# Folding the mixer's output gains into the output weights on GpSimd, with a new order of work in the mixer

**Trace summary.** One profiled execution on the slowest core, in us unless ns is written; L12 is line 12 of the kernel. 1 busy time (PEld: TensorE's weight loads), 2 busy tenths in 40 slices (PEclk: granted clock), 3 DMA queues, 4 the chain that ended last, 5 costly groups with the idle time before them and its releaser, 6 DMA issues.

```text
span 841.3 us, 15771 instructions; the slowest of 8 cores (833.8 to 841.3 us)
## 1 busy us (share of the span) xinstructions
PE 771.6 (92%) x4822; PEld 439.8 (52%) x4822; DVE 575.3 (68%) x1007; ACT 517.1 (61%) x995; POOL 241.2 (29%) x303
## 2 busy tenths in 40 slices
PE   1979899898977987999999999999999999999995
PEld 0334444444444544666666444467777677644442
DVE  3579999999997786888888211178888888821111
ACT  3189898898887898677777211176776766721111
POOL 3200203004031233455554200034444444410000
PEclk9979999999998999999999999999999999999998
DMA  7992253433564767878775663334344343204333
GB/s 184 173 216 66 76 138 90 119 82 102 111 128 103 149 107 121 188 126 138 134 132 101 139 124 51 50 51 71 56 77 68 60 77 65 38 16 67 51 51 50
DMA packets 31747, 83.00 MB, mean 99 GB/s; under 512 B 11952, under 2 KB 12720, under 8 KB 30768
## 3 DMA queue, kind: packets, MB, share of 16 engines
q0 software_dynamic: 15216, 56.14, 41.0%
q1 hardware_dynamic: 16448, 25.85, 9.9%
HBM read 99.67 MB, written 20.62 MB: 143 GB/s over the span
## 4 chain that ended last, share of the span: by engine, by line
PE 70%; DVE 9%; issue 8%; DMA 6%; ACT 5%; POOL 1%; DVEq 0%; ACTq 0%; SPq 0%; POOLq 0%
PE ps L1002 36%; PE ps L1036 21%; PE ps L662 5%; PE ps L742 3%; DMA sb_xio<-x 3%; PE ps L1006 3%; DMA sb_r<-w_in 2%; DMA h<-sb_hn2T 2%; DVE sb_arena L1731 1%; DVE sb_arena L1560 1%; DVE sb_arena L1633 1%; PE ps L673 1%; DVE sb_xio L1739 1%; DVE sb_sm L1583 1%; DVE sb_hn2T L1578 1%
## 5 line engine op out<-in xcount | busy, mean ns | idle before, releaser
L1002 PE MATMUL ps<-sb_hn2T,sb_xio 128*128 128x343 bf16 (+1 forms) x2304 | 350.8, 311 | 5.2 <-DVE sb_arena L2025 3.1
L2025 DVE SCALAR_TENSOR_TENSOR sb_arena<-ps,sb_cst,sb_arena 128x341 f32<-128x341 f32 (+2 forms) x576 | 303.5, 591 | 53.5 <-ACT sb_arena L1486 53.4
L1002 PEld LDWEIGHTS ps<-sb_hn2T,sb_xio 128*128 128x128 bf16 x2304 | 222.5, 98 | 117.5 <-issue 6.8
L1486 ACT ACTIVATE sb_arena<-ps,sb_cst 128x341 f32<-128x341 f32 (+2 forms) x288 | 186.4, 654 | 76.8 <-PE ps L1002 51.2
L512 POOL TENSOR_TENSOR sb_arena<-sb_arena 128x342 bf16<-128x342 f32 x144 | 131.2, 915 | 203.5 <-ACT sb_arena L1460 173.1
L1036 PE MATMUL ps<-sb_r,sb_arena 128*128 128x512 bf16 x816 | 176.4, 379 | 0.0
L1036 PEld LDWEIGHTS ps<-sb_r,sb_arena 128*128 128x128 bf16 x816 | 79.8, 98 | 95.9
L2051 DVE SCALAR_TENSOR_TENSOR sb_bc<-ps,sb_smf,sb_bc 128x1024 f32<-128x1024 f32 x17 | 21.8, 1284 | 155.4 <-ACT sb_smf L1513 155.4
L1508 ACT ACTIVATE sb_xio<-ps 128x1024 bf16<-128x1024 f32 x17 | 17.4, 1024 | 142.8 <-PE ps L1036 142.8
L662 PE MATMUL ps<-sb_arena,sb_r 128*128 128x512 bf16 (+1 forms) x480 | 99.3, 363 | 2.6 <-DVE sb_arena L1571 1.5
L1460 ACT ACTIVATE sb_arena<-sb_arena 128x342 f32<-128x342 f32 x144 | 70.9, 496 | 2.5 <-DVE sb_arena L2025 2.4
(11 more groups left out here) (120 smaller groups left out, 638.7 us busy)
## 6 DMA issues: line engine op xcount, KB each, us to landing
sb_xio<-w_up POOLq DMA_DIRECT2D x48, 512.0 KB, 5.8
sb_xio<-x SPq DMA_DIRECT2D x17, 512.0 KB, 7.6
sb_xio<-x POOLq DMA_DIRECT2D x17, 512.0 KB, 6.1
y<-sb_xio SPq DMA_DIRECT2D x17, 512.0 KB, 3.7
y<-sb_bc POOLq DMA_DIRECT2D x17, 512.0 KB, 5.4
sb_r<-w_down POOLq DMA_DIRECT2D x12, 512.0 KB, 7.5
sb_r<-w_in POOLq DMA_DIRECT2D x4, 1024.0 KB, 19.3
h<-sb_hn2T SPq DMA_DIRECT2D x9, 256.0 KB, 3.3
```

The lines of the kernel that those rows point to most:

```text
L1002: m = pe.matmul(bk[:, 0:n + 2], lhsT=wup[j % 3][:, kt, hb * 128:(hb + 1) * 128], rhs=hn2T[:, kt, t0:t0 + n + 2], start=(kt == 0), stop=(kt ...
L1486: act.activation(out=acc[:, 0:nq], in_=B[BANK[u] + i][:, 0:nq], func=AF.Identity, scale=C("wcf", 1, cc * 3), bias=C("bcf", 1, cc)).then_in ...
L2025: dve.scalar_tensor_tensor(out=acc[:, 0:nq], in0=bk[:, tap:tap + nq], scalar=C("wcf", 1, cc * 3 + tap), in1=acc[:, 0:nq], op0=ALU.mult, op ...
```

**Starting point.**

| quantity | value |
|---|---|
| time, median of 3 runs | 842.08 us (841.73 to 842.36) |
| the profiled execution's own time | 842.36 us |
| its span on the slowest core (core 6) | 841.3 us; the eight cores 833.8 to 841.3 |
| TensorE matmul busy | 771.6 us (92%) |
| VectorE busy | 575.3 us (68%) |
| ScalarE busy | 517.1 us (61%) |
| GpSimd busy | 241.2 us (29%) |

**Task.**

```python
def layer(x, ...):
    hn = rmsnorm(x, g_pre1)
    z = hn @ w_in                       # gate_a | xa | u | v, 512 columns each
    xa_c, new_conv = causal_dwconv(xa, conv_prev, w_conv_a, b_conv_a)
    h, h_last = rg_lru(xa_c, h0, w_r, b_r, w_i, b_i, lam, reset_first)
    ya = rmsnorm(h * jax.nn.gelu(gate_a), g_out_a)
    vn = layernorm(v, g_v, b_v)
    yb = rmsnorm(spatial_gate(u, vn, w_s, b_s), g_out_b)
    mix = jnp.concatenate([ya, yb], axis=-1) @ w_o
    x = x + rmsnorm(mix, g_post1)
    hn2 = rmsnorm(x, g_pre2)
    up = hn2 @ w_up
    upc, new_ffn = causal_dwconv(up, ffn_prev, w_conv_f, b_conv_f)
    f = (jax.nn.gelu(upc[..., :D_FF]) * upc[..., D_FF:]) @ w_down
    x = x + rmsnorm(f, g_post2)
```

**Modification.** The output weights now arrive in float32, over SyncE's queue, in two staging buffers that lie in `hn2T`, which is free at that time. GpSimd multiplies each row by its gain and writes bf16. `dve_ys` becomes one plain multiply over two channel groups. The squares of the second norm, which only feed a sum, go to the normalised tile's own buffer instead of to `hn2T`, and wait for the transposes that last read it. The identity comes over SyncE's queue in float32 and is copied by VectorE. The clearing of `hn2T`'s first two columns is put behind the staging. All five lists are reordered: the column sums of the spatial weights go ahead of the first norm, and much of the mixer is shuffled.

```diff
+    wof = [hn2T[:, :, :].rearrange("p a b -> p (a b)")[:, 4096 * i:4096 * i + 4096].bitcast(F32).rearrange("p (a b) -> p a b", a=2)
+           for i in range(2)]
...
+    def norm_done(n):
+        return p_tr, n + 1
...
+    def sp_wo(i):
+        if i >= 2:
+            sp.wait_ge(l_wg, 2 * (i - 1))
+        sp.dma_start(out=wof[i % 2], in_=wo_d[:, 2 * i:2 * i + 2, :]).then_inc(m_wo[i % 2], 16)
+
+    def sp_ident():
+        sp.dma_start(out=tb[0][:, 0:128], in_=ident_d[:, :]).then_inc(m_idb, 16)
...
     def sp_a():
-        sp_cst()
         sp_gpre()
         sp_load(0)
         sp_load(1)
+        sp_ident()
+        sp_cst()
         sp_load(2)
...
         sp_load(7)
+        sp_wo(0)
+        sp_wo(1)
+        sp_wo(2)
+        sp_wo(3)
         sp_load(8)
...
-    def pool_wo(k2):
-        pool.dma_start(out=wo_sb[:, 4 * k2:4 * k2 + 4, :], in_=wo_d[:, 4 * k2:4 * k2 + 4, :]).then_inc(m_wo[k2], 16)
+    def pool_wg(i):
+        pool.wait_ge(m_cst, 16)
+        pool.wait_ge(m_wo[i % 2], 16 * (i // 2 + 1))
+        for z in range(2):
+            kt = 2 * i + z
+            gain = C("goa", 1, kt) if kt < 4 else C("gob", 1, kt - 4)
+            pool.tensor_scalar(out=wo_sb[:, kt, :], in0=wof[i % 2][:, z, :], scalar1=gain, scalar2=None, op0=ALU.mult).then_inc(l_wg, 1)
...
     def pool_a():
-        pool_ident()
+        pool_ws()
         pool_win(1)
-        pool_ws()
         pool_win(0)
         pool_wri()
         pool_win(2)
+        pool_tp(0, 0)
         pool_win(3)
-        pool_wo(1)
-        pool_tp(0, 0)
         pool_tp(0, 1)
         pool_tp(0, 2)
-        pool_wo(0)
         pool_tp(0, 3)
+        pool_wg(0)
+        pool_wg(1)
+        pool_wg(2)
+        pool_wg(3)
         pool_tp(1, 0)
...
     def pe_a():
+        pe_c1()
+        pe_c2()
         pe_norm(1, 0)
...
     def act_pre2(k, s):
         act.wait_ge(m_ac[t % NXO], 16 * (t // NXO + 1))
-        if t > 8:
-            act.wait_ge(m_h2, 16 * (t - 8))
-        junk = hn2T[:, :, hcol(t):hcol(t) + 128] if t in TILES[0] else stg[:, :, :]
-        act.activation(out=junk, in_=xo[t % NXO].rearrange("p (a b) -> p a b", a=8), func=AF.Square,
+        n = NORM[(2, t)]
+        if n >= 2:
+            act.wait_ge(*norm_done(n - 2))
+        act.activation(out=xnb[n % 2][:, :], in_=xo[t % NXO], func=AF.Square,
...
     def dve_ys(k, g, h):
-        for j in (2 * h, 2 * h + 1):
-            dve.scalar_tensor_tensor(out=yT[:, 4 * g + j, 0:N], in0=src[:, j, 0:N], scalar=C(gain, 1, j),
-                                     in1=rg[:, g, 0:N], op0=ALU.mult, op1=ALU.mult).then_inc(v_ys, 1)
+        dve.tensor_tensor(out=yT[:, 4 * g + 2 * h:4 * g + 2 * h + 2, 0:N], in0=src[:, 2 * h:2 * h + 2, 0:N],
+                          in1=rg[:, g, 0:N].unsqueeze(1).to_broadcast([128, 2, N]), op=ALU.mult).then_inc(v_ys, 2)
```

More of the change, by code:

```diff
@@ L227, in _build @@
     m_wdn = [S("m_wdn%d" % k) for k in range(12)]
+    l_wg = S("l_wg")
+    v_hz = S("v_hz")
+    v_idb = S("v_idb")
     v_zero, a_lam, v_set, p_cs, v_cs = [S(n) for n in ("v_zero", "a_lam", "v_set", "p_cs", "v_cs")]
@@ L348, in sp_a @@
         sp_store(3)
+        sp_load(13)
+        sp_load(14)
         sp_load(15)
+        sp_load(16)
         sp_store(4)
@@ L358, in sp_a @@
         sp_h2(8)
-        sp_gvb()
         sp_h2(9)
+        sp_vns()
+        sp_store(11)
+        sp_store(12)
         sp_h2(10)
-        sp_store(11)
-        sp_vns()
         sp_h2(11)
-        sp_store(12)
-        sp_store(13)
         sp_h2(12)
         sp_h2(13)
+        sp_store(13)
+        sp_store(14)
+        sp_store(15)
         sp_h2(14)
@@ L568, in pool_a @@
         pool_tp(3, 2)
+        pool_acc(1, 2)
         pool_tp(3, 3)
+        pool_acc(1, 3)
         pool_acc(2, 0)
@@ L581, in pool_a @@
         pool_vs2()
+        pool_wup_first(1)
+        pool_acc(3, 0)
+        pool_unit(0, 0, 0)
         pool_wup_first(2)
+        pool_unit(0, 0, 1)
+        pool_acc(3, 1)
+        pool_acc(3, 2)
         pool_wup(0, 3)
-        pool_unit(0, 0, 0)
-        pool_unit(0, 0, 1)
-        pool_acc(3, 0)
         pool_unit(0, 0, 2)
-        pool_acc(3, 1)
+        pool_wup(0, 4)
         pool_unit(0, 1, 0)
@@ L784, in pe_a @@
         pe_u(0, 0)
+        pe_s(0, 2)
         pe_u(0, 1)
-        pe_s(0, 2)
-        pe_s(0, 3)
+        pe_u(0, 2)
         pe_g(0, 0)
@@ L792, in pe_a @@
         pe_ri(0, 2)
-        pe_u(0, 2)
         pe_norm(1, 5)
         pe_ri(0, 3)
+        pe_norm(1, 6)
+        pe_s(0, 3)
         pe_u(0, 3)
-        pe_norm(1, 6)
+        pe_norm(1, 7)
         pe_v(1, 0)
         pe_v(1, 1)
-        pe_norm(1, 7)
         pe_v(1, 2)
         pe_v(1, 3)
-        pe_ss(0, 1)
         pe_xa(1, 0)
         pe_xa(1, 1)
-        pe_ss(0, 0)
+        pe_ss(0, 1)
         pe_xa(1, 2)
         pe_xa(1, 3)
-        pe_g(1, 0)
         pe_s(1, 0)
         pe_s(1, 1)
+        pe_norm(1, 8)
+        pe_ss(0, 0)
+        pe_ri(1, 0)
+        pe_g(1, 0)
+        pe_g(1, 1)
+        pe_u(1, 0)
+        pe_ri(1, 1)
         pe_wo(0, 0)
[L813 to L816, removed]
         pe_u(1, 1)
+        pe_norm(1, 9)
+        pe_s(1, 2)
+        pe_s(1, 3)
         pe_u(1, 2)
-        pe_s(1, 2)
+        pe_u(1, 3)
         pe_wo(0, 1)
-        pe_g(1, 1)
         pe_g(1, 2)
         pe_g(1, 3)
-        pe_s(1, 3)
+        pe_norm(1, 10)
         pe_ri(1, 2)
-        pe_norm(1, 9)
         pe_ri(1, 3)
-        pe_u(1, 3)
-        pe_norm(1, 10)
         pe_wo(0, 2)
+        pe_v(2, 0)
+        pe_v(2, 1)
         pe_norm(1, 11)
+        pe_v(2, 2)
+        pe_v(2, 3)
         pe_ss(1, 1)
+        pe_norm(2, 0)
         pe_xa(2, 0)
         pe_xa(2, 1)
[L835 to L839, removed]
+        pe_norm(2, 1)
         pe_wo(0, 3)
-        pe_norm(2, 0)
         pe_xa(2, 2)
@@ L857, in pe_a @@
         pe_s(2, 3)
-        pe_norm(2, 2)
-        pe_wo(1, 1)
+        pe_wo(1, 0)
         pe_norm(1, 12)
+        pe_g(2, 0)
+        pe_g(2, 1)
         pe_g(2, 2)
         pe_g(2, 3)
+        pe_wo(1, 1)
+        pe_ri(2, 2)
         pe_norm(2, 3)
-        pe_ri(2, 2)
         pe_ri(2, 3)
         pe_ss(2, 1)
+        pe_norm(1, 13)
         pe_v(3, 0)
-        pe_norm(1, 13)
-        pe_wo(1, 2)
         pe_norm(1, 14)
@@ L874, in pe_a @@
         pe_v(3, 3)
-        pe_wo(1, 3)
-        pe_norm(2, 4)
+        pe_wo(1, 2)
         pe_xa(3, 0)
-        pe_ss(2, 0)
         pe_xa(3, 1)
         pe_xa(3, 2)
+        pe_s(3, 0)
+        pe_s(3, 1)
+        pe_wo(1, 3)
         pe_xa(3, 3)
-        pe_wo(2, 0)
-        pe_norm(2, 5)
+        pe_ri(3, 0)
+        pe_norm(2, 4)
+        pe_ss(2, 0)
+        pe_ri(3, 1)
+        pe_u(3, 0)
+        pe_u(3, 1)
         pe_g(3, 0)
         pe_g(3, 1)
[L886 to L894, removed]
+        pe_wo(2, 0)
+        pe_s(3, 2)
+        pe_s(3, 3)
         pe_g(3, 2)
+        pe_norm(2, 5)
         pe_g(3, 3)
         pe_ri(3, 2)
+        pe_wo(2, 1)
         pe_ri(3, 3)
+        pe_norm(2, 6)
+        pe_u(3, 2)
         pe_norm(2, 7)
-        pe_s(3, 2)
-        pe_u(3, 2)
-        pe_s(3, 3)
+        pe_u(3, 3)
         pe_norm(1, 16)
-        pe_u(3, 3)
+        pe_wo(2, 2)
+        pe_v(4, 0)
         pe_xa(4, 0)
-        pe_norm(2, 8)
-        pe_v(4, 0)
         pe_xa(4, 1)
+        pe_ss(3, 1)
         pe_xa(4, 2)
-        pe_ss(3, 1)
-        pe_xa(4, 3)
         pe_wo(2, 3)
         pe_ss(3, 0)
+        pe_xa(4, 3)
         pe_u(4, 0)
-        pe_u(4, 1)
+        pe_norm(2, 8)
         pe_s(4, 0)
+        pe_g(4, 0)
+        pe_g(4, 1)
+        pe_ri(4, 0)
+        pe_ri(4, 1)
+        pe_wo(3, 0)
         pe_s(4, 1)
         pe_s(4, 2)
-        pe_s(4, 3)
[L920 to L925, removed]
+        pe_u(4, 1)
+        pe_u(4, 2)
+        pe_norm(2, 9)
+        pe_u(4, 3)
+        pe_g(4, 2)
+        pe_s(4, 3)
         pe_g(4, 3)
-        pe_u(4, 2)
-        pe_u(4, 3)
+        pe_wo(3, 1)
         pe_ri(4, 2)
         pe_ri(4, 3)
-        pe_wo(3, 0)
+        pe_ss(4, 1)
         pe_norm(2, 10)
@@ L934, in pe_a @@
         pe_unit(0, 0, 1)
-        pe_wo(3, 1)
+        pe_wo(3, 2)
         pe_unit(0, 0, 2)
         pe_unit(0, 1, 0)
-        pe_ss(4, 1)
-        pe_norm(2, 11)
+        pe_wo(3, 3)
         pe_unit(0, 1, 1)
         pe_unit(0, 1, 2)
-        pe_wo(3, 2)
         pe_unit(0, 2, 0)
+        pe_norm(2, 11)
+        pe_unit(0, 2, 1)
+        pe_unit(0, 2, 2)
+        pe_unit(0, 3, 0)
         pe_norm(2, 12)
-        pe_unit(0, 2, 1)
+        pe_unit(0, 3, 1)
         pe_ss(4, 0)
-        pe_wo(3, 3)
-        pe_unit(0, 2, 2)
         pe_norm(2, 13)
[L950 to L953, removed]
         pe_unit(0, 3, 2)
         pe_unit(0, 4, 0)
+        pe_wo(4, 0)
+        pe_norm(2, 14)
         pe_unit(0, 4, 1)
-        pe_norm(2, 15)
         pe_unit(0, 4, 2)
         pe_unit(0, 5, 0)
+        pe_norm(2, 15)
         pe_unit(0, 5, 1)
@@ L1219, in act_a @@
         act_ex(0, 1)
+        act_mu(0, 0)
         act_sq1(1, 1)
-        act_mu(0, 0)
         act_sq1(1, 2)
```

(452 more changed lines are left out.)

114 lines of the change are left out of this document (40 added, 74 removed), and 32 rows, old and new, of the table RING_SEQ.

**Forecast.** Transfers were taken to bound the first 60 us, a nearly full VectorE 80 to 240 us, TensorE alone after about 320. Sum: 842.1 - 3 (idle) - 1 (clock) + 1 (spatial weights) - 3 (gains) = 836 us, between 828 and 843.

**After the run.** The kernel now needs 1.4% more time.

The kernel before took 842.1 us (median of 4 runs, 841.73 to 842.36), the changed one 853.9 us (852.73, 853.92 and 853.95; here and in the experiments, runs in which one die had a lower granted clock, as in two more of this kernel, are left out). The ratio is 1.0136, with a 95% interval of 1.0116 to 1.0156. The profiled execution took 853.95 us and its span on the slowest core, core 5, was 852.9 us; the cores lie between 843.0 and 852.9.

What follows compares the result with a forecast made beforehand.

Steps and rivals of the forecast that it cites:

- the new order can win or lose some us, and I count none: Mixer: the reordered lists could gain or lose some us; no time was counted for them.
- the removal of that wait: Middle of the mixer: the squares no longer wait for h's transfers, under 1 us on the path.
- after about 320 us TensorE alone bounds, and nothing there changes: End of the kernel, after about 320 us: TensorE is the only limit and the change alters nothing there.
- The start: First 60 us: output weights leave w_in and x; 3 us less TensorE idle, 1 us from clock, about 1 us back.
- the spatial weights ahead of x: Start: loading the spatial weights before x gives back about 1 us of the gain.
- VectorE in the middle: 80 to 240 us: gain products fall from 24.9 to 19.6 us on VectorE; 3 of about 5 us counted.
- The fold's terms: Start and middle: 3 us idle time, 1 us clock and 3 us from gains leaving VectorE.
- GpSimd's multiplies: Middle: eight multiplies, about 3.2 us each, 25 us in all, while GpSimd is idle, ending before the next block's conv work.
- The strongest way to the other side: Late conv taps and x loads, ScalarE stalled by squares; VectorE idles some 8 us, 846 us; slower had chance 0.16.

**Why the prediction was wrong.**

The forecast was 836 us, 6 us faster; the change took 853.9 us, 11.8 us slower (ratio 1.0136, 1.0116 to 1.0156), outside the range of 828 to 843.

**Main cause: the new order makes VectorE wait for the stores of the staging tile.** In the second half of the second norm (tiles 8 to 16) every transposed tile goes through one staging buffer, so the next copy must wait until the last store has landed. The new list puts tile 10's copy late, at 287.9 us, behind the scans and several units of the channel mixer, and tile 11's copy 6.1 us after it, while the store takes 11.78 us to land. VectorE waited 13.5 us in three such waits on the slowest core, and 0 in the kernel before, where the copies of tiles 10 to 16 are 9.6 to 18.5 us apart (18.5 from tile 10 to tile 11). With a second staging tile and nothing else altered the kernel took 840.3 us, 13.6 us less. With only tile 10's copy moved forward it took 844.3 us. With the new order and the old gains it took 854.2 us, with the folded gains and the old order 841.0 us. So the order, with the new place of the squares that it needs, carries the whole loss and the fold none of it. Two things met there, closer copies and slower stores: the nine stores landed in 2.9 to 6.0 us before and in 2.8 to 11.8 us after.

**The step that failed: "the new order can win or lose some us, and I count none".** The reordering was the largest part of the diff and got no term. The profile of before held the warning, and I took it for the opposite: ScalarE waited 4.0 us in four waits for stores to `h` in its squares, and the prediction booked the removal of that wait as a small gain. That wait held each tile's squares, and with them its copy, behind the last store. Moving the squares to another tile did not free the staging tile any sooner; it let the squares run ahead of the stores (tile 12's stood at 271.8 us, 16 us ahead of tile 10's copy), and under the new order the wait turned up on VectorE, in the longer form, with the channel mixer's units queued behind it.

**A second step that failed: "after about 320 us TensorE alone bounds, and nothing there changes".** Of the 74 matmul instructions missing in 280 to 400 us, 45 are missing in 320 to 400 (508 before, 463 after), TensorE's busy time there fell from 74.94 to 70.87 of 80 us, and VectorE waited for a store until 321.0 and again until 347.0 us. The mixer's last tiles and their copies lie in that stretch, so a change to the mixer's lists reaches it.

**The start (3 us of idle time and 1 us of clock counted, for output weights that no longer load beside `w_in` and x; 1 us given back for the spatial weights ahead of x).** The transfers did land earlier, but not for that reason. The weights `w_in` landed at 28.5 and not 31.9 us and the fifth tile at 42.3 and not 44.8, yet each of these transfers took longer than before (16.98 against 16.09 us, 13.67 against 12.81). What changed is the issue: in the kernel before, GpSimd issued the spatial weights in front of this part of `w_in`, after the first tiles of x had landed; in the changed one it issues them from 1.6 us on. The part goes out 4.3 us earlier, 2.5 us of it by this and 1.8 us since the first tiles landed earlier. With the new order and the output weights loaded as before, `w_in` landed at 28.3 to 30.3 us on the three cores whose chain of waits runs the same way (29.9 to 32.0 on five cores before, 28.1 to 30.0 on five after); with the folded gains and the old order, 28.9 to 32.7 on six. So the gain was the order's, and the spatial weights, which the forecast charged at 1 us, stood at its source; no run moved them alone. The granted clock of 40 to 60 us went the same way: 0.72 to 0.83 over the cores before, 0.83 to 1.00 after and with the new order alone, 0.74 to 0.83 with the fold alone. None of it stayed. On the slowest core TensorE's busy time in 40 to 60 us rose from 14.29 to 15.32 us, but in 60 to 80 us it fell from 19.11 to 16.35, with 2.7 us in one wait for VectorE's copies, and at 80 us it had done 266 matmul instructions against 262. The transfers had been only just ahead of the next limit.

**VectorE in the middle (3 us counted, for the gains' products that leave it).** The durations were right: 1225 ns was forecast for the new product and 1212 measured, and VectorE's busy time in 80 to 280 us fell from 187.45 to 181.08 us. TensorE's busy time there did not rise (177.64 and 176.71). VectorE was nearly full without being the only limit: 6.4 us freed on it became idle time on it, some of it in waits for ScalarE and for GpSimd's conv taps. The fold's terms were too large: with the old order the whole fold, start and middle together, gave 1.1 us (0.9988, interval 0.9974 to 1.0002) where 3 + 1 + 3 = 7 were counted for it.

**GpSimd's multiplies (25 us, no cost).** Right: they ran from 51.2 for 25.68 us, done before the taps of the second block at 81.5. The single one took 2828 to 4262 ns. The taps of later blocks went from 1582 to 1955 ns on average (1581 with the new order alone, 1745 with the fold alone), but VectorE waited only 1.6 us for them in 80 to 280 us. The Trainium skill (GPSIMD Engine Reference, the section on specifications) calls GpSimd's SBUF interfaces shared with VectorE, with contention where VectorE's instruction is in a 2-port perf mode or has two SBUF inputs; the spread of the multiplies' durations, all of one shape, agrees with that, though no run here tells it from other causes.

**The strongest way to the other side (846 us).** The direction had a chance of 0.16, but by another road: late conv taps, and ScalarE stalled by the squares' new wait for transposes. Neither came: the squares' only idle time in front of them was 0.7 us, for x, and the second block's taps were on time. VectorE did wait 5.5 us for taps of the first block, at 26 to 33 us and so ahead of the multiplies, where it had not waited before; it did so with the new order alone (5.8 us) and not with the fold alone, so this too belongs to the order. I had looked for a new wait where the diff adds one, and the one that decided had been there all along.

**Why the store was so slow is less certain.** In 284 to 301 us the software queue, with two transfers of `w_up` and two of x, took 83.1% of the DMA engines' time with 691 packets; the store's 1024 or so short packets belong to the 1040 packets of the other queue, which took 8.1%. That is 0.33 us a packet (0.831 x 16 x 17 us / 691) against 0.02. In the same stretch of the kernel before the software queue had 337 packets, with no transfer of `w_up` issued in it, and the store there landed in 2.9 us, though all queues together kept the DMA engines busy for 81.7% of the time against 91.8%. The Trainium skill (DMA: Bandwidth & Descriptors, section on queues, rings and completion order) says that each DMA engine takes turns between its queues packet by packet, and the trace agrees as far as it goes: short packets that alternate with long ones would wait mostly for the long ones. No run varied the `w_up` transfers or the packet size of the store, so this part is argued and not shown. What is shown is that the length of the store costs next to nothing once the copy does not wait for it: with the second staging tile the stores took up to 12.5 us and the kernel 840.3.

Left open: how much of the last 1.8 us under the kernel before (840.3 against 842.1 us) is the new order's own. The fold gives about 1.1 of it, and a second staging tile under the old order was not run. Nor does a run show what one wait of TensorE costs that the changed kernel has and the kernel before has not: 5.0 us near 244 us, for a copy by GpSimd, in the kernel with two staging tiles as well.

**What to carry to other kernels.**

Go through a reordering as a list of buffers: for each single-buffered tile with a store or load in its cycle, compare the distance between its writes in the new list with the transfer's landing time in the stretch's traffic, not with the median. A wait that a change "removes" from one engine may be what guards a buffer, as here; ask which engine will meet it next and what stands behind it in that engine's list. A nearly full engine is a limit only if the others are not nearly full as well: forecast a gain from time freed on it by a run with that part alone, or count a small share.

**What the runs showed of the hardware that was not expected.**

- The same 256 KB store took from 2.8 to 11.8 us to land in one execution (median of nine 6.2 us after; 2.9 to 6.0 us, median 3.3, before).
- A 7 us gap of TensorE costs more than its length: 32 matmuls right after it took 7.32 us against 4.84 at the full clock, with a granted clock of 0.50 in 304 to 308 us, and 0.83 in 300 to 320.
- Removing one wait of 6.5 us, by moving one copy, gave 9.6 us (853.9 to 844.3).
- A 1 MB load of `w_in` took 16.1 to 17.8 us on five cores with the output weights' load no longer issued behind it, and 15.5 to 16.6 us on five cores with it: it was no shorter.
